# Five small VectorE instructions set ahead of two expert tiles, with the wait that precedes them

### What is the reference?

```python
def _moe(h, p):
    t = h.reshape(n * l, d)
    gl = (t @ p['w_router_group']).astype(f32) + p['b_router_group'].astype(f32)
    gi = jnp.argmax(gl, axis=-1)
    ...
    wv, wi = lax.top_k(pe, TOP_K_INNER)
    wv = wv / jnp.sum(wv, axis=-1, keepdims=True) * p_top
    eidx = gi[:, None] * EXPERTS_PER_GROUP + wi
    combine = jnp.einsum('tk,tke->te', wv, jax.nn.one_hot(eidx, N_EXPERTS, dtype=f32)).astype(t.dtype)
    for e in range(N_EXPERTS):
        a = t @ p['w_gate'][e]
        u = t @ p['w_up'][e]
        out = out + combine[:, e:e + 1] * ((jax.nn.silu(a) * u) @ p['w_down'][e])
```

### What was edited?

The wait for `tokens_rdy` at 2, the reduction into `same_row` and the four copies into `cwq` were issued after VectorE's steps 1 and 2. They are now issued before them, directly behind the two instructions that build `picks`. Nothing else is changed: the same instructions run, and GpSimd still clears `cwq` and raises `tokens_rdy` to 2 behind its own step 1.

```diff
             picks_of(0)
             picks_of(1).then_inc(picks_rdy, 1)
-            tile_step(1, 1)
-            tile_step(2, 0)
             dve.wait_ge(tokens_rdy, 2)
             V.tensor_reduce(same_row, ident[:, :].rearrange("p (q r) -> p r q", q=4), AX.X, ALU.add)
             for q in range(4):
                 ins = V.tensor_copy(cwq[32 * q:32 * q + NS], cw[0:NS, :, 4])
             ins.then_inc(picks_rdy, 1)
+            tile_step(1, 1)
+            tile_step(2, 0)
             with dve.Fori(1, NE // 2 - 2) as i:
                 tile_step(i * 2 + 1, 1)
                 tile_step(i * 2 + 2, 0)
```

### Where does the old version spend its time?

The page is one execution under the profiler, slowest core; times in us unless marked ns, Lnnn a source line. Parts: engine busy times, 40 slices in busy tenths (PEclk is TensorE's granted clock), DMA queues, the critical chain, the costliest instruction groups (busy, mean ns, idle before and its releaser), DMA issues.

```text
span 727.0 us, 9232 instructions
## 1 busy us (share of the span) xinstructions
PE 650.4 (89%) x3176; PEld 313.5 (43%) x3176; DVE 256.0 (35%) x553; ACT 158.5 (22%) x312; POOL 97.2 (13%) x165
## 2 busy tenths in 40 slices
PE   8999999999999999996899999987878777778895
PEld 4488888874456533332233333322222222223331
DVE  7798997188265612111010111100000100001047
ACT  3677511132322111110011111101001111001033
POOL 5100000000000311222012121211211112112000
PEclk9999999999999899998999999999999999999999
DMA  9533005569747699999999999999999999999993
GB/s 326 223 116 113 5 1 190 183 238 430 299 154 267 250 430 420 424 423 422 429 425 425 425 424 422 423 425 425 426 424 426 425 425 422 429 422 425 411 352 129
DMA packets 32692, 244.48 MB, mean 336 GB/s; under 512 B 7344, under 2 KB 8016, under 8 KB 19584
## 3 DMA queue, kind: packets, MB, share of 16 engines
q1 hardware_dynamic: 25592, 233.95, 78.2%
q0 software_dynamic: 5280, 8.24, 3.1%
q10 hardware_dynamic: 1768, 1.53, 0.7%
HBM read 235.76 MB, written 17.09 MB: 348 GB/s over the span
## 4 chain that ended last, share of the span: by engine, by line
PE 65%; DMA 11%; DVE 11%; another core or an unknown queue 5%; ACT 3%; issue 3%; SPq 1%; POOLq 0%; POOL 0%; DVEq 0%
PE psA L1480 33%; PE psB L1480 30%; DMA mem<-in_w_gu 7%; DVE mem L785 4%; DMA mem<-y_d 2%; DVE mem L1009 1%; DMA mem<-x_d,mem 1%; PE psA L1485 1%; PE psB L1485 1%; ACT front_c L709 1%; DMA y_d<-mem 1%; ACT mem L717 1%; DVE mem L924 1%; DMA mem<-in_w_vb 1%
## 5 line engine op out<-in xcount | busy, mean ns | idle before, releaser
L1480 PE MATMUL psA<-mem 128*128 128x260 f32 (+8 forms) x848 | 200.8, 476 | 8.6 <-DMA mem<-in_w_down 6.3
L1480 PE MATMUL psB<-mem 128*64 128x512 f32 (+6 forms) x710 | 153.4, 489 | 14.0 <-DMA mem<-in_w_down 4.7
L1480 PEld LDWEIGHTS psA<-mem 128*128 128x128 f32 (+4 forms) x848 | 108.1, 160 | 82.7 <-issue 61.1
L1480 PE MATMUL psA<-mem,front_c 128*64 128x512 f32 (+2 forms) x548 | 121.1, 581 | 17.7 <-DMA mem<-in_w_gu 15.7
L1480 PE MATMUL psB<-mem,front_c 128*64 128x512 f32 (+3 forms) x554 | 119.8, 570 | 15.6 <-DMA mem<-in_w_gu 15.6
L1480 PEld LDWEIGHTS psB<-mem 128*64 128x64 f32 (+3 forms) x710 | 73.6, 160 | 78.5 <-issue 57.4
L1480 PEld LDWEIGHTS psA<-mem,front_c 128*64 128x64 f32 (+1 forms) x548 | 40.5, 142 | 95.7 <-issue 69.4
L1480 PEld LDWEIGHTS psB<-mem,front_c 128*64 128x64 f32 (+2 forms) x554 | 40.7, 141 | 92.9 <-issue 66.5
L1184 DVE SCALAR_TENSOR_TENSOR front_c<-psA,tiny,front_c 64x512 f32<-64x512 f32 x16 | 12.1, 755 | 183.7 <-ACT front_c L709 171.1
L785 DVE TENSOR_TENSOR mem<-mem 128x512 f32<-128x512 f32 (+15 forms) x109 | 65.8, 618 | 23.5 <-ACT mem L616 19.6
L1184 DVE SCALAR_TENSOR_TENSOR front_c<-psB,tiny,front_c 64x512 f32<-64x512 f32 x16 | 12.1, 755 | 171.3 <-ACT front_c L709 164.6
(11 more groups left out here) (260 smaller groups left out, 381.5 us busy)
## 6 DMA issues: line engine op xcount, KB each, us to landing
mem<-in_w_gu SPq DMA_DIRECT2D x61, 2048.0 KB, 34.6
mem<-in_w_down SPq DMA_DIRECT2D x30, 2048.0 KB, 44.0
mem<-in_w_out SPq DMA_DIRECT2D x2, 2048.0 KB, 8.1
y_d<-mem SPq DMA_DIRECT2D x1, 4096.0 KB, 11.8
mem<-y_d SPq DMA_DIRECT2D x8, 512.0 KB, 8.4
mem<-in_w_gu SPq DMA_DIRECT2D x6, 512.0 KB, 4.6
mem<-in_w_down SPq DMA_DIRECT2D x3, 1024.0 KB, 5.3
mem<-in_w_gu SPq DMA_DIRECT2D x3, 1024.0 KB, 8.8
```

The source lines that it names most:

```text
L1480: return nc.tensor.matmul(out, lhsT, rhs, start=start, stop=stop, skip_group_check=True)
```

### How long did it take before?

| what | us |
|---|---|
| median of three runs | 728.67 |
| the profiled execution, its own time | 728.67 |
| its span in the trace | 727.0 |
| PE busy (share of the span) | 650.4 (89%) |
| DVE busy (share of the span) | 256.0 (35%) |
| POOL busy (share of the span) | 97.2 (13%) |
| chain that ended last: PE psA L1480 + PE psB L1480 | 33% + 30% |
| chain that ended last: DMA mem<-in_w_gu | 7% |
| VectorE in step 1: gated product, root copy, copy of the turned rows | 0.75, 0.15, 0.69 |

### Did it help?

The edit cost 0.52% of the run time.

The changed kernel takes 732.26 us (median of five runs, 731.67 to 734.11) against 728.67 us (now the median of five runs too, 728.03 to 729.48). The ratio is 1.0052, with a 95% interval of 1.0036 to 1.0068. The profiled execution took 733.16 us, with a span of 731.5 us, so it is 0.9 us above the median, and times read from its trace can be longer than a median run's by that much.

What follows compares the result with a forecast made beforehand. The prediction took the weight stream to bound the time from about 254 to 690 us. At most about 1 us of DMA idle was expected, hence 728.7 + 0.7 = 729.4 us, range 728.0 to 732.5 us.

Steps and rivals of the forecast that it cites:

- GpSimd ends the clearing at 267.6 us and the chain stays put: On GpSimd, clearing `cwq` behind the scatter of tile 0 ends at 267.6 us, unchanged, since nothing there needs VectorE's step 1.
- TensorE stalls 5.6 us: TensorE wants VectorE's rows at 264.7 us but gets them at about 270.4 us, so it stalls 5.6 us.
- 2.2 us for a slow restart: After TensorE's stall, 2.2 us added for restarting at clock 0.50; TensorE and later load issues come about 7.8 us later.
- the unit issued at 265.2 us lands at 278.3 us; the next issue, at about 276 us, is still ahead of that: DMA queue at the stall: next weight load moves from 268.4 to about 276 us, before the previous unit lands at 278.3 us.
- the second narrow place, behind the further tile, has 1.5 us left: Load issued at 335.2 us lands at 370.8 us; next issue moves from 361.5 to about 369.3 us, leaving 1.5 us.
- The slower case that the prediction named: Slower restart or later queue start idles the weight stream 3 us at one narrow place: 731.7 us; slower overall had 0.38.

### Why was the prediction right in direction and too small in size?

The prediction saw the mechanism and forecast 729.4 us in a range of 728.0 to 732.5 us. The kernel took 732.26 us: inside the range, near its upper end, and slower by 3.6 us where 0.7 us was forecast. The largest chance, 0.57, was put on a change within 0.2%, and that was the wrong outcome to favour.

**The main cause.** The moved wait puts GpSimd's scatter of tile 0 ahead of a copy on VectorE that TensorE needs. TensorE idles 6.47 us, restarts at half clock, and the issues of weight loads move back by 9.1 us. The DMA queue there was not deep enough: the engines dropped from about 425 GB/s to 32 GB/s in the window from 276 to 278 us, 3.6 us of transfer were missed, and from 254 to 690 us the weight stream sets the end. With the same order on VectorE but the awaited clearing done early, the ratio to the kernel before was 1.0002 (0.9992 to 1.0012); with the wait alone moved it was 1.0057 (1.0040 to 1.0074), against 1.0052 for the whole change.

**Step "GpSimd ends the clearing at 267.6 us and the chain stays put": right.** It ended at 267.73 us.

**Step "TensorE stalls 5.6 us": under-sized, 6.5 us measured.** I added the durations of the instructions and left out the gaps: 0.59 us before the gated product, and 0.5 us from the end of the copy (270.95 us) to the first matmul (271.48 us). The durations that I named add up to 270.2 us and a stall of 5.5 us; I wrote 270.4 and 5.6 us. The five instructions that I added (1.03 us) turned out to cost at most 0.1 us: with them taken out from behind the wait the gated product began 1.49 us after the clearing, with them 1.58 us after in the changed kernel and 1.49 to 1.51 us after in three others.

**Step "2.2 us for a slow restart": right in kind and nearly in size.** I gave no working for the 2.2 us. The load issue came 9.1 us late. From the start of tile 2's gate and up product to the issue took 6.07 us (271.48 to 277.55 us) in place of 3.64 us (264.72 to 268.36 us), so 2.4 us are the restart; the other 6.6 us are the later start of the product. With the stall filled by 5.85 us of idle matmuls, that product took 7.09 us in place of 9.46 us, the issue came 6.5 us late, and the kernel was 0.9 us slower than before, not 3.6 us. So the half clock (0.50 is 1.2 of 2.4 GHz) turned a stall that costs about 1 us into one that costs 3.6 us. The Trainium skill, page TensorE: Matmul & The Clock Gate, section "What's actually happening", says that "the default state is throttled, and activity releases the throttle"; the trace agrees, with a granted clock of 0.50 in the windows from 270 to 276 us behind the idle and 1.00 from 278 us on.

**Step "the unit issued at 265.2 us lands at 278.3 us; the next issue, at about 276 us, is still ahead of that": wrong, and the largest error.** From it came the 0.7 us of lost time in the sum. A landing is not the end of the data. In the changed kernel that unit landed at 277.9 us (265.05 + 12.8), so even the issue at 277.55 us was ahead of the landing, and 3.6 us of transfer were missed all the same. The DMA share was already 0.58 from 275 to 276 us and 0.16 from 276 to 277 us: most engines ran out of data at about 275.3 us, 2.6 us before the landing that I measured by, and the last weights moved between 276.50 and 276.75 us. New data began only 0.7 us after the issue. The next load thus came about 2.3 us after most engines had run out, and its data 3 us after; the issue that I forecast, at 276 us, would have been too late as well. (The time of the first unit was also off: it was issued at 264.9 us before the change, not at 265.2 us, and landed at 278.1 us.) The Trainium skill, page DMA: Bandwidth & Descriptors, section "Anatomy of one DMA — SWDGE (gpsimd) path", has most of a fixed cost of about 2.0 us for each DMA behind the last byte, as confirmation of the write. The loads here are issued by SyncE, not GpSimd, and the trace agrees in kind, with 1.1 to 1.4 us from the last weights to the landing. The rest of the 2.6 us is that the engines did not run out together.

**Step "the second narrow place, behind the further tile, has 1.5 us left": right as a place, and hidden here.** In the changed kernel the first hole had already held the stream back, and 0.4 us were missing at the second. The place is real: with the same stall moved one tile later, where the queue was deeper (16.7 us to landing in place of 13.2 us), 3.9 us went missing 80 us afterwards, behind the further tile, and the kernel was 1.0038 times as long as before.

**The slower case that the prediction named**, a stream idle for 3 us at one of the two places and 731.7 us, came true in size (3.6 us, 732.26 us). Of the two reasons given for it, a slower restart was not it (2.4 us where 2.2 us was taken), and a queue that starts late was a part (0.7 us). A stall 0.9 us longer and engines that ran out 2.6 us before the landing were not named, so that the size fits is in part luck.

**What stays open.** In the profiled executions the span grew by 4.5 us, of which 3.0 us are there when the last tiles begin. Then the last scatter took 8.95 us to land in place of 7.62 us. It took 7.78 us in the run without a stall and 8.43 to 8.88 us in the four others with one or a filled one; I have no cause for that.

### What carries over to other kernels?

Before you move a wait, follow what raises its semaphore all the way back: here a clearing of 0.12 us sat behind a scatter that waited for the output of a whole tile. In a kernel bound by a stream of loads, a stall of the consumer costs nothing as long as the queue holds data, so compare the next issue, delayed by the stall and the slow restart, with the moment the engines run out of data and not with the last landing. Add the time until new data begins, 0.7 us here. Look for the shallowest queue up to the point where the consumer catches up, for a delay taken where the queue is deep is paid at the shallow place.

### What did the runs show of the hardware that I had not expected?

- A 2 MB load in an empty queue took 8.2 us to land (issued at 277.55 us), where 2.1 MB at 425 GB/s are 4.9 us. Its data began 0.7 us after the issue. At the end of a filled queue the landing (277.9 us) came 2.6 us after the engines had fallen below half busy and 1.1 to 1.4 us after the last packets with weights.
- With two register loads between the wait and the first arithmetic, VectorE began that arithmetic 1.49 us after the clearing ended, and five small instructions put in between moved that to no more than 1.58 us. The reduction that stands directly behind the wait began 0.04 us after it. That the register loads take the time was not tried by itself.
- Idle matmuls kept the granted clock at 1.00 through a 6.4 us stall and saved about 2.5 us of issue delay (12.50 to 9.95 us between two issues). A float32 matmul of the 128 by 128 identity took 0.23 us (9.64 us for 42), and stands as two instructions in the trace.
